# mLSTM output gates projected chunk by chunk, with their sigmoid from exponential and logarithm

**Trace summary.** How to read it: one execution, slowest core, us unless ns; L and a number is a source line. 1 busy time by engine, 2 the same in 40 slices (tenths; PEclk the granted TensorE clock), 3 DMA queues, 4 the chain that set the end, 5 groups by cost and what they waited for, 6 DMA issues and landing times.

```text
span 2289.3 us, 44341 instructions; the slowest of 8 cores (2272.5 to 2289.3 us)
## 1 busy us (share of the span) xinstructions
PE 1973.7 (86%) x15052; PEld 1174.1 (51%) x15198; DVE 1125.7 (49%) x1904; ACT 1107.0 (48%) x2168; POOL 495.9 (22%) x537
## 2 busy tenths in 40 slices
PE   4688999887579999999997889998747999999996
PEld 3345665444246566666653445654423666665543
DVE  5665665677544234324412657667764423431532
ACT  3746778777343035225404578887754312330321
POOL 1112234654500000000101012346460000000110
PEclk9788999997589999999998899999958999999998
DMA  9998887624428668958885211332252775796895
GB/s 201 251 137 87 102 101 120 94 59 121 113 38 106 79 81 155 150 74 144 105 102 102 53 20 20 61 73 55 58 136 83 98 87 75 122 166 80 129 168 90
DMA packets 314233, 234.68 MB, mean 103 GB/s; under 512 B 68704, under 2 KB 288928, under 8 KB 312992
## 3 DMA queue, kind: packets, MB, share of 16 engines
q0 software_dynamic: 263536, 148.34, 52.1%
q1 hardware_dynamic: 41120, 56.23, 8.4%
q10 hardware_dynamic: 9360, 27.26, 3.4%
HBM read 338.19 MB, written 39.06 MB: 165 GB/s over the span
## 4 chain that ended last, share of the span: by engine, by line
PE 71%; DVE 8%; ACT 7%; issue 7%; DMA 4%; POOL 2%; DVEq 0%; ACTq 0%; POOLq 0%; SPq 0%
PE psum L570 44%; PE psum L997 20%; DMA RING<-mlp_w 1%; DMA AH<-ada_w 1%; ACT BUF L1486 1%; PE psum L784 1%; DVE GSC L1022 1%; DVE LE L1033 1%; ACT LR L1486 1%; ACT H L1486 1%; DVE GPL L1033 1%; PE psum L792 1%; DMA ST<-x 1%; ACT GRS L1486 1%; PE psum L812 1%
## 5 line engine op out<-in xcount | busy, mean ns | idle before, releaser
L570 PE MATMUL psum<-H,RING 128*128 128x384 bf16 (+2 forms) x2799 | 479.6, 334 | 24.3 <-ACT H L1486 21.8
L570 PEld LDWEIGHTS psum<-H,RING 128*128 128x128 bf16 x2816 | 276.5, 98 | 222.7 <-issue 31.3
L997 PE MATMUL psum<-A1Y,RING 128*128 128x384 bf16 (+2 forms) x2100 | 358.8, 331 | 8.5 <-DVE XT L1030 6.2
L1030 DVE SCALAR_TENSOR_TENSOR XT<-psum,MOD,XT 128x384 f32<-128x384 f32 (+2 forms) x176 | 104.3, 626 | 467.3 <-PE psum L997 405.4
L1486 ACT ACTIVATE TM<-psum 128x384 f32<-128x384 f32 (+2 forms) x352 | 175.5, 499 | 298.4 <-PE psum L570 210.1
L997 PEld LDWEIGHTS psum<-A1Y,RING 128*128 128x128 bf16 x2112 | 205.9, 98 | 159.0 <-issue 14.2
L1022 DVE TENSOR_TENSOR A1Y<-TM 128x384 bf16<-128x384 f32 (+2 forms) x264 | 149.5, 570 | 190.0 <-ACT TM L1486 189.6
L1486 ACT ACTIVATE H<-XT 128x384 bf16<-128x384 f32 (+2 forms) x88 | 42.5, 525 | 267.2 <-DVE XT L1030 267.2
L1022 DVE TENSOR_TENSOR GSC<-psum,CB 128x1024 bf16<-128x1024 f32 x108 | 131.7, 1219 | 78.9 <-PE psum L764 61.9
L1967 POOL DMA_DIRECT2D RING<-mlp_w x48 | 54.8, 1141 | 503.2 <-PE psum L997 339.8
L1964 POOL DMA_DIRECT2D RING<-mlp_w x48 | 42.2, 878 | 463.1 <-PE psum L570 340.3
(11 more groups left out here) (226 smaller groups left out, 3260.1 us busy)
## 6 DMA issues: line engine op xcount, KB each, us to landing
RING<-mlp_w POOLq DMA_DIRECT2D x96, 1024.0 KB, 10.8
AH<-ada_w POOLq DMA_DIRECT2D x40, 512.0 KB, 11.3
XT<-xs ACTq DMA_DIRECT2D x5, 3072.0 KB, 13.5
xs<-XL SPq DMA_DIRECT2D x8, 1152.0 KB, 21.5
xs<-XT ACTq DMA_DIRECT2D x3, 3072.0 KB, 18.9
ST<-x SPq DMA_DIRECT2D x16, 512.0 KB, 6.6
LXS<-xc SPq DMA_DIRECT2D x32, 256.0 KB, 3.0
out<-LASTB SPq DMA_DIRECT2D x16, 512.0 KB, 7.3
```

The costliest lines, as they stand in the source:

```text
L570: inst = e.matmul(out, lhsT=lhsT, rhs=rhs, start=(i == 0), stop=(i == len(pairs) - 1))
L997: inst = e.matmul(ps(b * 512, n), lhsT=v3(RING[i % NR], 256)[:, f % 16, kt * 128:(kt + 1) * 128], rhs=a1t(l, f, t0 - p0, n), start=(f == 0 ...
L1030: return e.scalar_tensor_tensor(out=out, in0=in0, scalar=sc, in1=in1, op0=op0, op1=op1)
```

**Timings so far.**

| what | value |
|---|---|
| time, median of 3 runs | 2287.78 us (2285.14 to 2290.72) |
| time of the profiled execution | 2290.88 us |
| its span, slowest core | 2289.3 us |
| spans of the cores | 2272.5 to 2289.3 us |
| TensorE busy | 1973.7 us (86%) |
| VectorE busy | 1125.7 us (49%) |
| ScalarE busy | 1107.0 us (48%) |
| GpSimd busy | 495.9 us (22%) |
| chain that ended last | TensorE 71%, VectorE 8%, ScalarE 7%, issue 7%, DMA 4%, GpSimd 2% |
| landing of a modulation half (AH<-ada_w), 512 KB | median 11.3 us |

**Reference program.**

```python
yb, yc = ...            # gated linear attention (GLA) and mLSTM outputs, 384 channels each
y_raw = jnp.concatenate([ya[0] + ya[1], yb[0] + yb[1], yc[0] + yc[1]], axis=-1)
gate = jnp.concatenate([jax.nn.gelu(ga), jax.nn.silu(gb), jax.nn.sigmoid(oc)], axis=-1)
y = head_rmsnorm(y_raw, head_norm_g) * gate     # oc = h @ w_in[:, columns of the mLSTM gate]
```

**Patch.** The Sigmoid of the mLSTM gates (chunks 15 to 29) becomes exp(-ln(1 + exp(-x))), three passes on ScalarE, the first two in place in PSUM. Each of these chunks is projected in step n+1 and passed through ScalarE in step n+2. The bursts at steps 21, 26 and 31 are gone; those of the GLA groups at 6, 11 and 16 stay. The last ten modulation halves get other steps, buffers and load times.

```diff
-NPAIR = 28
+NPAIR = 30
 def half_step(j):
-    return 1 + j // 2 if j < NPAIR else 15 + j - NPAIR
+    return 1 + j // 2 if j < NPAIR else [16, 17, 17, 18, 19, 19, 20, 21, 23, 25][j - NPAIR]
 def half_slot(j):
-    return j % 4 if j < NPAIR else j % 2
+    return j % 4 if j < NPAIR else [0, 0, 1, 0, 0, 1, 0, 1, 1, 1][j - NPAIR]
+def half_load(j):
+    i = half_ahead(j)
+    return half_step(j) - 1 if i is None else max(half_step(j) - 1, half_step(i) + 1)
...
 # TensorE, at the end of step n
-                if n % 5 == 1 and 0 <= n - 6 < NF:
+                if n % 5 == 1 and 0 <= n - 6 < 15:
                     for m in range(n - 6, n - 1):
                         projected('g', m, (a_at, 'g', l, m))
+                if 15 <= n - 1 < NF:
+                    projected('g', n - 1, (a_at, 'g', l, n - 1))
                 if 0 <= n - 1 < NF:
                     values(n - 1)
...
 # ScalarE
+            def output_gate(n):
+                gi, c = divmod(n, 5)
+                t0, w, _ = CHUNKS[c]
+                b = ps(bank['g', l, n], w)
+                e.wait_ge(*pe_at.at('g', l, n))
+                act(b, b, AF.Exp, scale=-1.0).then_inc(*a_at.up('ge', l, n))
+                e.wait_ge(*a_at.at('ge', l, n))
+                act(b, b, AF.Ln, bias=EPSC[:, 1:2]).then_inc(*a_at.up('gl', l, n))
+                e.wait_ge(*a_at.at('gl', l, n))
+                act(Y[:, gi + 2, t0:t0 + w], b, AF.Exp, scale=-1.0).then_inc(*a_at.up('g', l, n))
...
 # early in step n
                 if 0 <= n - 2 < NF and is_gla(n - 2):
                     value_copy(n - 2)
+                if 0 <= n - 2 < NF and not is_gla(n - 2):
+                    output_gate(n - 2)
...
 # at the end of step n
-                if n % 5 == 1 and 0 <= n - 6 < NF:
+                if n % 5 == 1 and 0 <= n - 6 < 15:
                     for m in range(n - 6, n - 1):
...
-                        act(Y[...], ps(bank['g', l, m], w), AF.Silu if gi < 3 else AF.Sigmoid).then_inc(...)
+                        act(Y[...], ps(bank['g', l, m], w), AF.Silu).then_inc(...)
...
 # GpSimd
-                        if half_step(j) - 1 == n:
+                        if half_load(j) == n:
                             ada_half(j)
```

More of the change, by code:

```diff
@@ L1826, in scalar_program @@
                         e.wait_ge(*pe_at.at('g', l, m))
-                        act(Y[:, gi + 2, t0:t0 + w], ps(bank['g', l, m], w), AF.Silu if gi < 3 else AF.Sigmoid).then_inc(*a_at.up('g', l, m))
+                        act(Y[:, gi + 2, t0:t0 + w], ps(bank['g', l, m], w), AF.Silu).then_inc(*a_at.up('g', l, m))
             def squares(key, p, s, ks):
```

**Forecast.** In mixer steps 17 to 31 no engine bound alone; time went in hand-overs. Per layer, group 3's 2.6 us less 3, groups 4 and 5's 13 us less 5, left about 7.5 us, 15 in all: 2273 us, between 2256 and 2292.

**After the run.** Slower: a run takes 1.4% more time than it did.

The changed kernel took 2318.58 us (median of 5 runs), the kernel before 2287.78 us: a ratio of 1.0142, 95% interval 1.0128 to 1.0155. It is slower by 31 us where 15 us less were forecast.

The account below looks back on a forecast made before the run.

Parts of the forecast that it names:

- the side given a chance of 0.17: Whole kernel: slower than the kernel before by over 0.2%, chance 0.17.
- that stand on the chain of waits almost whole: Bursts of five gate projections: some 8 to 9 us of TensorE each, almost all of it on the chain of waits.
- Group 3 in full steps, "nothing for TensorE": Group 3's projections move into full steps: no TensorE gain, 2.6 us of table loads back, about 3 us lost to longer passes.
- Groups 4 and 5, "half of 8.5 us as absorbed": Steps with a fifth idle absorb half of 8.5 us: 4 us a group, plus 2.6 us of table loads, so 13 us.
- The longer sigmoid: ScalarE gates: three passes for one, 1.5 us more a chunk; 0.5 us taken back in each of ten late steps, 5 us.
- The twelve table loads: ScalarE: twelve table loads of 1.28 us go, 15 us; entered as 2.6 us a group.
- The modulation halves: Loaded in the step that uses them, median landing 11.3 us; would hold TensorE some us more, only in the slower case.
- The way to the other side: Strongest slower case: longer passes lengthen each of 30 steps by nearly 1.5 us and halves hold TensorE; near 2298 us.
- a loop between ScalarE and TensorE: In the slower case, it already closes every step, so 1.5 us of longer passes lengthen each of 30 steps nearly as much.

**Why the prediction was wrong.**

The forecast was 15 us faster, 2273 us; the time was 31 us slower, 2318.6 us, outside the range and on the side given a chance of 0.17.

**The main cause.** The bursts of five gate projections looked like 8 us of TensorE on the path, six times over. They stood over something else. At the end of each group VectorE runs two state scans of together 5.2 to 6.3 us, and TensorE can't go on before these and what they hold up: the VectorE work queued behind them at one boundary, at another GpSimd, two of whose products took 3.5 us each beside the scans and 1.3 us without them; at the third, both. With the burst gone TensorE waits at the three boundaries of layer 1 4.9 us, 5.8 us and 4.0 and 1.9 us. So in layer 1 the three boundary steps returned 3.0, 1.9 and 4.8 us, 9.7 us instead of some 24, while the projections and the longer sigmoid lengthened the other steps by 21 us. The proof is a pair of runs: with the mLSTM state scans left out (zeros stored in their place) the kernel before did not move (1.0004 of its time), the changed one fell from 1.0142 to 1.0032, and layer 1 then took the same in both, 269.0 and 268.6 us.

**The step that failed: "that stand on the chain of waits almost whole".** The chain showed the burst as one piece of 8.14 us, and that was read as what its removal returns. A chain names what ended last, not what would have ended last without it. With seven eighths of the bursts' matmuls left out, about 40 us of work, the kernel gained 8.8 us (0.9962); some 13 us of the difference came back as slower matmuls, at a mean granted clock of 0.917 against 0.927. Even without the scans the step does not hold: there the boundary steps of layer 1 returned 5.9, 7.1 and 8.4 us, 21 us where the forecast had entered some 33 for bursts and table loads, and about as much as the other steps lost. So the scans made most of the loss, and without them there was still no gain in layer 1. VectorE's 17.01 us of 19.6 in the boundary step was there to be read in the trace before.

**Group 3 in full steps, "nothing for TensorE".** The sum counted what the steps lose (1.7 us each for 512 columns) against a full return at step 21. The loss came as said: steps 16 to 21 of layer 1 grew by 1.7 to 1.8 us each, 8.7 us. The return was 3.0 us.

**Groups 4 and 5, "half of 8.5 us as absorbed".** The steps of a group were to grow by 4.25 us from this and by 2.5 us from the longer sigmoid. In layer 1 those of group 4 grew by 4.4 us in all, and those of group 5 by 5.9 us and 1.8 more at step 32, so the size was fair. The gap in it was again the return, 1.9 and 4.8 us where 8.5 and a pair of table loads had been entered.

**The longer sigmoid.** 5 us a layer had been taken off for it in the late steps and 3 us in the early ones. With one exponential in place of the three passes, chunk by chunk, the kernel took 2310.8 us (1.0078), so two passes cost some 0.64%, 15 us, or 7 a layer: the right size. ScalarE's busy time grew by 16 us (1107.0 to 1122.9) and not by 27, as the two added passes take 0.61 and 0.66 us where 1.5 us had been entered. It is not one fixed cost, as the same three passes inside the bursts cost 0.18% (4 us), where ScalarE had been idle between the projections; and with the scans left out layer 1 showed no loss with all three passes in it. The effects overlap and don't add up. The twelve table loads, 15 us of ScalarE, are already given back in those 0.18%, so they did not bring a gain of their own that shows. The Trainium skill, ScalarE: Activation LUTs, section What ACT_TABLE_LOAD costs, puts a switch at about 1283 ns for the load and 1380 ns for a drain; the load is 1.28 us in the trace of the kernel before, but no such drain is to be seen around it (in layer 0, on core 0, the activation before ends at 474.82 us, the load runs from 474.84 to 476.12 and the next activation begins at 476.13), so 1.28 us is what counted here.

**The modulation halves.** They stood only in the sentence on the other side, as "some us more", and were left out of the sum. The new plan alone, put into the kernel before, cost 0.43%, about 10 us, of which 6.0 us show in the late steps of layer 0 and none in layer 1: one step grew from 10.3 to 18.3 us because TensorE waited 7.4 us in the mean of the cores (5.1 to 10.4) for a half whose DMA was issued behind four weight loads. The plan was not free to choose: two of the halves' four buffers lie where the gates of groups 4 and 5 are written, so gates that come earlier push the halves out earlier. In the changed kernel the same wait was 3.9 us in the mean (2.3 to 6.1), and layer 0 lost 4.9 us more than layer 1. The median landing of 11.3 us that the prediction quoted was a hint; that the wait would fall in the step with the other loads was not read from the program.

**The way to the other side.** It named 2298 us, from longer passes that a loop between ScalarE and TensorE hands on to every step, and from modulation halves that hold TensorE. The halves were right, the loop half right, and the scans under the bursts, which took the time past 2298 us, were missing.

**What to carry to other kernels.**

Before work is moved off the chain, look at what the other engines do in its shadow: if one of them is near the length of the step (here VectorE, 17 us of 19.6), removing the visible piece only uncovers it. Leave the one engine out in a trial and then the other; that the kernel before did not gain from the loss of its scans while the changed one did said more than any sum of busy times. Here the gate projections cost least where the pipeline waited for something else, and an operand buffer that shares memory with an output ties its loads to the output's time.

**What the runs showed of the hardware.**

GpSimd's elementwise work took almost three times as long while VectorE ran the state scans: a product of 128x512 took 3.55 and 3.54 us beside the two state scans and 1.26 and 1.27 us where the scans were left out. The scans lose as well: in layer 1 of the kernel before the pair took 5.2 us at step 21, where GpSimd was nearly idle, and 6.3 us at step 26, where it computed.

```profile
1511.16 5.24 DVE L1233 TENSOR_TENSOR_SCAN GS<-GU,GDF 128x1170 bf16<-128x1170 f32 x2 [0.84 <-ACT GU L1486]
```

The Trainium skill, SBUF — State Buffer, in the section Terms, tells of one pair of ports that the two engines share under an exclusive lock, with the loser blocked for the length of an instruction; the trace agrees in kind, GpSimd losing 2.3 us to each scan of about 3.1 us.

A wait of TensorE was followed by slower matmuls. On core 0 of the changed kernel, behind the 4.87 us wait at step 21 of layer 1:

```profile
1529.23 0.40 PE L808 MATMUL psum<-CB,ZB 128*128 128x260 bf16 x2 [4.87 <-DVE GZ L1038]
...
1530.51 3.16 PE L576 MATMUL psum<-BUF,WB0q 128*128 128x512 bf16 x8
```

```profile
1524.00:1529.00 5.00, 0.36 (x2) 0.00 (x0) 5.00 (x5) 4.01 (x8) 3.44 (x4) 1.00 1.77 172
1530.00:1534.00 4.00, 4.00 (x23) 1.76 (x22) 2.77 (x7) 0.62 (x2) 1.70 (x2) 0.62 0.23 79
```

The clock was still at its full 2.4 GHz during the wait (1.00), with TensorE busy for 0.36 of 5 us, and fell after it, to a mean of 0.62 in the 4 us from 1530 on, that is 1.2 GHz for most of them. The eight matmuls of 512 columns took 3.16 us; at step 26 of the same core, with the clock at 1.00, eight of them took 1.89 us:

```profile
1592.55 1.89 PE L576 MATMUL psum<-BUF,WB1k 128*128 128x512 bf16 x8 [0.44 <-POOL LSQ L2077]
```

So some 1.3 us more came behind the wait. Why the clock falls is not shown by these runs, only that it followed the idle time.
